# Memory attention with its query products on token partitions, three units ahead, and merge gates among its last units

**Profiler page.** How to read it: one execution, slowest core, us unless ns; L and a number is a source line. 1 busy time by engine, 2 the same in 40 slices (tenths; PEclk the granted TensorE clock), 3 DMA queues, 4 the chain that set the end, 5 groups by cost and what they waited for, 6 DMA issues and landing times.

```text
span 2919.1 us, 46197 instructions; the slowest of 8 cores (2912.7 to 2919.1 us)
## 1 busy us (share of the span) xinstructions
PE 2855.9 (98%) x15689; PEld 1414.8 (48%) x16002; DVE 1034.2 (35%) x1852; ACT 1240.5 (42%) x2126; POOL 206.9 (7%) x298
## 2 busy tenths in 40 slices
PE   6999999999999999999999999999999999999999
PEld 3555555444454444444445555554444444444444
DVE  3344444223453422122213444441335544221111
ACT  5577777233451432134116777761425314310110
POOL 1211000001000001010000000000110000000000
PEclk9999999999999999999999999999999999999999
DMA  7899602426353645584652312213454526544222
GB/s 162 95 123 128 69 12 34 68 36 87 54 105 45 199 119 145 164 204 127 142 93 31 47 25 34 34 25 57 65 66 59 101 52 212 125 131 166 94 80 101
DMA packets 306563, 271.31 MB, mean 93 GB/s; under 512 B 112122, under 2 KB 259232, under 8 KB 306336
## 3 DMA queue, kind: packets, MB, share of 16 engines
q0 software_dynamic: 169312, 153.65, 32.2%
q1 hardware_dynamic: 136096, 114.33, 15.4%
q10 hardware_dynamic: 928, 0.35, 0.0%
HBM read 293.99 MB, written 50.86 MB: 118 GB/s over the span
## 4 chain that ended last, share of the span: by engine, by line
PE 95%; issue 2%; ACT 1%; DMA 1%; DVE 1%; ACTq 0%; DVEq 0%; POOL 0%; POOLq 0%
PE bank L1038 76%; PE bank_tr L1038 6%; PE bank L1114 4%; PE bank L1098 4%; PE bank L946 3%; DMA W<-w_in 1%; PE bank_tr L1065 1%; PE bank L1102 0%; ACT sq L1205 0%; ACT pb L1239 0%; PE bank_tr L946 0%; PE bank L1053 0%; ACTq L1149 0%; ACT tmp L1229 0%; DVE tmp L1451 0%
## 5 line engine op out<-in xcount | busy, mean ns | idle before, releaser
L1038 PE MATMUL bank<-R,W 128*128 128x512 bf16 x4190 | 1001.9, 379 | 6.7
L1038 PEld LDWEIGHTS bank<-R,W 128*128 128x128 bf16 x4320 | 417.0, 98 | 471.6 <-issue 3.1
L1239 ACT ACTIVATE pb<-bank,bias_all,key_scale 128x512 bf16<-128x512 f32 (+3 forms) x640 | 440.1, 711 | 170.0 <-PE bank L1098 103.5
L1038 PE MATMUL bank<-VYC,W 128*128 128x512 bf16 (+1 forms) x1580 | 360.6, 370 | 1.2
L1038 PE MATMUL bank<-R,VYC 128*128 128x512 bf16 x1452 | 327.1, 379 | 1.1
L1245 ACT ACTIVATE tmp<-bank 128x512 f32<-128x512 f32 x192 | 114.6, 597 | 449.2 <-PE bank L1038 449.0
L1269 ACT ACTIVATE tmp<-bank 128x512 f32<-128x512 f32 x176 | 104.9, 597 | 465.3 <-PE bank L1038 465.1
L1494 DVE TENSOR_TENSOR VYC<-bank,tmp 128x512 bf16<-128x512 f32 x176 | 121.5, 692 | 458.6 <-PE bank L1038 390.1
L1038 PEld LDWEIGHTS bank<-VYC,W 128*128 128x128 bf16 x1600 | 156.4, 98 | 177.1 <-issue 1.8
L1114 PE MATMUL bank<-VYC,pb 128*128 128x129 bf16 x2176 | 229.1, 220 | 8.1 <-DVE tmp L1394 4.7
L1114 PEld LDWEIGHTS bank<-VYC,pb 128*128 128x128 bf16 x2176 | 171.5, 98 | 133.9 <-issue 8.8
(11 more groups left out here) (129 smaller groups left out, 2428.9 us busy)
## 6 DMA issues: line engine op xcount, KB each, us to landing
W<-w_in POOLq DMA_DIRECT2D x63, 512.0 KB, 7.8
xt<-x SPq DMA_DIRECT2D x52, 512.0 KB, 6.4
Q<-out SPq DMA_DIRECT2D x64, 256.0 KB, 3.3
out<-Q SPq DMA_DIRECT2D x64, 256.0 KB, 3.1
VYC<-w_fg POOLq DMA_DIRECT2D x24, 512.0 KB, 6.8
W<-w_fo POOLq DMA_DIRECT2D x24, 512.0 KB, 4.4
W<-w_fu POOLq DMA_DIRECT2D x22, 512.0 KB, 6.3
VYC<-w_fu POOLq DMA_DIRECT2D x22, 512.0 KB, 3.8
```

Of the source, the lines that this page charges most:

```text
L1038: m = nc.tensor.matmul(out, lhsT=l, rhs=r, start=(i == 0), stop=(i == len(pairs) - 1))
L1239: act(out=pbs[place[step]][:, c0:512], in_=bank[place[("qk", k)]][:, c0:512], func=AF.Exp, scale=key_scales(h, j // 4)[:, j % 4:j % 4 + 1] ...
```

**Old kernel.**

| | before |
|---|---|
| time, median of 3 runs | 2920.67 us |
| time of the profiled execution | 2920.66 us |
| its span on the slowest core | 2919.1 us |
| spans of the 8 cores | 2912.7 to 2919.1 us |
| TensorE busy with matmuls (PE) | 2855.9 us, 98% |
| weight loads (PEld) | 1414.8 us, 48% |
| ScalarE (ACT) busy | 1240.5 us, 42% |
| VectorE (DVE) busy | 1034.2 us, 35% |
| chain that ended last | PE 95%, issue 2%, ACT 1%, DMA 1%, DVE 1% |

**Computes.**

```python
def rms_norm(x, g):
    xf = x.astype(jnp.float32)
    y = xf * lax.rsqrt(jnp.mean(xf * xf, axis=-1, keepdims=True) + EPS)
    return (y * g.astype(jnp.float32)).astype(x.dtype)

def memory_cross_attention(q, mem_n, w_mem_kv, q_g, k_g):   # 4 heads of 256 channels
    ...
    q = rms_norm(q, q_g)
    k = rms_norm(k, k_g)
    logits = jnp.einsum('bshd,bmhd->bhsm', q, k,
                        preferred_element_type=jnp.float32) / math.sqrt(XA_HEAD_DIM)
    p = jax.nn.softmax(logits, axis=-1).astype(v.dtype)
    return jnp.einsum('bhsm,bmhd->bshd', p, v).reshape(b, s, XA_WIDTH)

merged = (jax.nn.sigmoid(ga) * (y_conv @ w_br_conv[l])
          + jax.nn.sigmoid(gb) * (y_fox @ w_br_fox[l])
          + jax.nn.sigmoid(gc) * (y_xa @ w_br_xa[l]))
```

**Patch.** Each query product now has 128 tokens on the partitions and the 256 channels of a head in the columns; a bank holds two token blocks. `ACTIVATE` with `accum_out` squares it and sums each row, so the `ss` step of the queries and its matmuls are gone; the logarithm and exponential are taken of four columns; the scaling writes token rows, and a new DMA transpose (`qtr`) turns them into the layout that the logits read. The query gain is multiplied into the key gain. Products and norm of a unit stand three units ahead of its logits, those of the first three units among the last chunks of the convolution's merge. The gates of the first token blocks of the attention's merge are placed between its last four units, with the first two projections.

```diff
@@ -229,7 +229,7 @@
 
 def xq_norm(b, hx, T):
     k = ("xq", b, hx, T)
-    return [("ss", k), ("rln", k), ("rs", k)] + [("kqn", ("xq", b, hx, c, T)) for c in range(2)]
+    return [("rln", k), ("rs", k)] + [("kqn", ("xq", b, hx, c, T)) for c in range(2)] + [("qtr", k)]
 
 
 def order_xa(b):
@@ -239,8 +239,8 @@
     out = []
     for n in range(1, len(seq) + 2):
         chunk = []
-        if n < len(seq):
-            chunk += xq_products(b, *seq[n])
+        if n + 2 < len(seq):
+            chunk += xq_products(b, *seq[n + 2]) + xq_norm(b, *seq[n + 2])
         if 0 <= n - 1 < len(seq):
             for mc in range(2):
                 k = (b,) + seq[n - 1] + (mc,)
@@ -250,8 +250,6 @@
             for q in range(4):
                 chunk += [("xpv", k + (q,)), ("xrec", k + (q,)), ("xnorm", k + (q,))]
             chunk.append(("xtr", k))
-        if n < len(seq):
-            chunk += xq_norm(b, *seq[n])
         out.append(chunk)
     return out
 
@@ -318,10 +316,13 @@
         chunks += order_first_head(b) + fox[:-1] + [merge[0][:2]] + fox[-1:] + [merge[0][2:]]
         chunks += merge[1:28] + [[("xload", ("m", b, 0)), ("xload", ("m", b, 1))]] + merge[28:]
         merge = order_merge(b, "conv")
-        chunks += weave(merge[:28], order_mem(b), 1) + weave(merge[28:], [xq_products(b, 0, 0), xq_norm(b, 0, 0)], 1)
+        chunks += weave(merge[:26], order_mem(b), 1)
+        chunks += weave(merge[26:], [part for T in range(3) for part in (xq_products(b, 0, T), xq_norm(b, 0, T))], 1)
         xa, merge = order_xa(b), order_merge(b, "xa")
-        chunks += xa[:-2] + merge[:1] + xa[-2:-1] + merge[1:2] + xa[-1:]
-        chunks += [[("xload", ("2", b, t)) for t in range(5)]] + [merge[2], merge[4], merge[3]] + merge[5:]
+        gate, proj = [m[:2] for m in merge], [m[2:] for m in merge]
+        chunks += xa[:-4] + gate[0:2] + xa[-4:-3] + gate[2:4] + xa[-3:-2] + [proj[0], gate[4]] + xa[-2:-1]
+        chunks += [proj[1], gate[5]] + xa[-1:] + [[("xload", ("2", b, t)) for t in range(5)]]
+        chunks += [proj[2], gate[6], proj[4], proj[3], gate[7]] + proj[5:8] + merge[8:]
 
         wo = order_wo(b)
         chunks += wo[:10] + weave(order_ffn_in(b, 0), wo[10:], 5)
...
@@ -517,16 +518,15 @@
             if k not in begun:
 
                 if k[0] == "xq":
-                    ring = mm_ring["mk"] if first_slot(k) else ("all", range(8))
+                    ring = ("early", (4, 5, 6, 7)) if first_slot(k) else ("all", range(8))
                 else:
                     ring = ("any", range(7)) if k[1] == "xa" else mm_ring.get(k[0], ("P", (0, 1, 2, 3)))
                 at_ = next_of(*ring) if ring[0] in IN_TURN else soonest_free(ring[1])
                 take(("mm", k), "bank", at_, mm_frees[k[0]](k))
                 begun.add(k)
         elif kind == "ss":
-            ring = {"kq": ("S", (0, 1, 2)), "mk": ("mss", (6,)), "xq": ("mss", (6,))}[k[0]]
-            late = k[0] == "xq" and not first_slot(k)
-            take(step, "bank", soonest_free(range(8)) if late else next_of(*ring), ("rln", k))
+            ring = {"kq": ("S", (0, 1, 2)), "mk": ("mss", (6,))}[k[0]]
+            take(step, "bank", next_of(*ring), ("rln", k))
         elif kind == "tr":
             take(step, "bank", TR, ("tre", k))
         elif kind == "wf" and k[1] == 0:
...
@@ -772,9 +793,18 @@
         def key_scales(h, T):
             return key_scale[:, (h % 2) * NT + T * 4:(h % 2) * NT + T * 4 + 4]
 
-        def xq_tile(hx):
-            c0 = 8192 + (hx % 2) * 4096
-            return VYC[:, c0:c0 + 4096].rearrange("p (a b) -> p a b", a=2)
+        def xq_tile(k):
+
+            c0 = 8192 + place[("xqd", k)] * 1024
+            return VYC[:, c0:c0 + 1024]
+
+        def xq_rows(k):
+            s = place[("xqt", k)]
+            return xnbs[s][:] if s < 2 else VYC[:, 14336:15360]
+
+        def xq_sums(k):
+            s = place[("sq", k[:3] + (0,) + k[3:])]
+            return xss[:, 4 * s:4 * s + 4]
 
         def tcols(T):
             return slice(T * 512, (T + 1) * 512)
@@ -860,6 +890,15 @@
                     c0 = V_END + (hx * 4 + T) * 1024
                     nc.sync.dma_start_transpose(out=VYC[:, c0:c0 + 1024].rearrange("p (a b) -> p a b", a=8),
                                                 in_=yx_tile(k)[0]).then_inc(s_xtr[s], 16)
+                elif kind == "qtr":
+                    e.wait_ge(*at("kqn", k[:3] + (1,) + k[3:]))
+                    e.wait_ge(*at("mm", ("proj", "fox", k[1], 7, 3)))
+                    free = before[("xqd", k)]
+                    if free:
+                        e.wait_ge(*at(*free))
+                    s, value = qtr_value[k]
+                    nc.sync.dma_start_transpose(out=xq_tile(k).rearrange("p (a b) -> p a b", a=8),
+                                                in_=xq_rows(k)).then_inc(s_qtr[s], 16)
                 elif kind == "yload":
                     b, hb, half, tl = k
                     r0 = b * S + (hb * 8 + tl) * 128
...
@@ -1032,6 +1070,17 @@
                             e.wait_ge(*transposed(("2", k[1], k[2] * 8 + k[4] * 4 + 3)))
                         elif what == "fo":
                             e.wait_ge(*at("fmul", (k[1], k[2], NF - 1, k[4] // 4)))
+                    if what == "xq":
+                        _, b, hx, c, T = k
+                        w = chunks_of(k)[0]
+                        e.wait_ge(s_w[w_place[w]], w_value[w])
+                        for i in range(2):
+                            t0 = T * 512 + (2 * c + i) * 128
+                            for kc in range(KC):
+                                m = nc.tensor.matmul(out[:, i * 256:(i + 1) * 256], lhsT=H(b)[:, kc, t0:t0 + 128],
+                                                     rhs=chunk_tile(w)[:, kc, :], start=(kc == 0), stop=(kc == KC - 1))
+                        m.then_inc(sem["mm"], 1)
+                        continue
                     for i in range(first, end):
                         l, r, c = pairs[i]
                         e.wait_ge(s_w[w_place[c]], w_value[c])
@@ -1041,10 +1090,8 @@
                 elif kind == "ss":
                     if k[0] == "kq":
                         tiles, n = [("sq", k)], 512
-                    elif k[0] == "mk":
+                    else:
                         tiles, n = [("sq", k + (c,)) for c in range(2)], NMEM
-                    else:
-                        tiles, n = [("sq", k[:3] + (c,) + k[3:]) for c in range(2)], 512
                     e.wait_ge(s_ones, 2)
                     for tile in tiles:
                         e.wait_ge(*at(*tile))
@@ -1118,9 +1165,10 @@
                 elif kind == "xqk":
                     b, hx, T, mc = k
                     e.wait_ge(*at("kqn", ("mk", b, hx, 1)))
-                    e.wait_ge(*at("kqn", ("xq", b, hx, 1, T)))
-                    group(bank[place[step]], [(xa_kT[:, 2 * hx + c, mc * 128:(mc + 1) * 128],
-                                               xq_tile(hx)[:, c, tcols(T)]) for c in range(2)], sem["xqk"])
+                    e.wait_ge(*turned_xq(("xq", b, hx, T)))
+                    xq = xq_tile(("xq", b, hx, T)).rearrange("p (t c n) -> p c t n", t=4, c=2)
+                    group(bank[place[step]], [(xa_kT[:, 2 * hx + c, mc * 128:(mc + 1) * 128], xq[:, c])
+                                              for c in range(2)], sem["xqk"])
                 elif kind == "xpv":
                     b, hx, T, q = k
                     e.wait_ge(*at("xvones", b))
@@ -1200,12 +1248,32 @@
                 elif kind == "sq":
                     n = NMEM if k[0] == "mk" else 512
                     e.wait_ge(*at("mm", k))
+                    if k[0] == "xq":
+                        _, b, hx, c, T = k
+                        if free:
+                            e.wait_ge(*at(*free))
+                        if first_slot(k) and T == 0 and c == 0:
+                            e.wait_ge(*at("ss", ("mk", b, 3)))
+                        else:
+                            e.wait_ge(sem["sq"], nth[step] - 1)
+                        sums = xq_sums(("xq", b, hx, T))
+                        for i in range(2):
+                            m = act(out=sqs[c][:, i * 256:(i + 1) * 256],
+                                    in_=bank[place[("mm", k)]][:, i * 256:(i + 1) * 256], func=AF.Square,
+                                    accum_out=sums[:, 2 * c + i:2 * c + i + 1])
+                        m.then_inc(sem["sq"], 1)
+                        continue
                     if free:
                         e.wait_ge(*at(*free))
                     act(out=sqs[place[step]][:, 0:n], in_=bank[place[("mm", k)]][:, 0:n], func=AF.Square).then_inc(
                         sem["sq"], 1)
                 elif kind == "rln":
                     n = NMEM if k[0] == "mk" else 512
+                    if k[0] == "xq":
+                        sums = xq_sums(k)
+                        e.wait_ge(*at("sq", k[:3] + (1,) + k[3:]))
```

(64 more changed lines are left out.)

**Predicted.** The prediction took TensorE to bound the kernel, with PE never waiting in the memory attention. Sum: 2920.7 - 13.8 + 1.9 - 2.2 + 1.0 = 2907.6 us; predicted 2907.5 us, range 2902 to 2914 us.

**After the run.** New time over old: 1.0055, so slower.

The changed kernel takes 2938.88 us (median of 5 runs; the kernel before beside it 2921.84 us). The ratio is 1.0055, 95% interval 1.0041 to 1.0069. The profiled run took 2938.34 us. The spans of the cores are 2924.4 to 2936.7 us, their median 2928.8 us; before, the median was 2915.6 us. In some runs one die or both ran at a lower clock; the medians include such runs, the ratios leave them out, and for the last experiment, where all three runs were of this kind (median 3073.63 us), the die at full clock is compared.

What follows compares the result with a forecast made beforehand.

Steps and rivals of the forecast that it cites:

- The step that failed: Memory attention: PE never waits, so only work taken off it shortens the stage; transfers, longer lead, eviction forms lie beside.
- Its own way to end slower: Query products at 0.120 us each give back 12 us, waits on transposes and table switches 5 us; about 2924 us.
- The removed matmuls: Memory attention: two ones matmuls summing squares go, 0.43 us for each of 32 units, 13.8 us saved.
- The 256-column products: Query products as 32 matmuls of 256 columns: 3.46 to 3.52 us per unit, 1.9 us added in all.
- The rival price of 0.120 us per matmul: Query products with fresh weight loads cost what the key products' row divides out to, giving back 12 us.
- Hand-over: Between key products and first unit: the three-unit lead removes 2.2 us of PE waiting for DVE.
- The end of the stage: Projection of the last 512 tokens follows the last unit more closely: 0.5 us per sequence, 1.0 us added.
- the gates between the last units: Attention's last units: gates placed between them keep PE fed there; no separate gain in the sum.

Runs made afterwards that it cites:

- the last experiment: Changed kernel with the query scaling multiplying by ones and waiting only for its own product's squares; spans 2901.0 to 2909.8 us on the die at full clock.

**Why the prediction was wrong.**

**The main cause.** Forecast were 2907.5 us (2902 to 2914), measured 2938.88 us. The kernel became slower because the query products wait for a PSUM bank. The change puts the query norm in front of the attention's steps in the list, so the banks of one unit's products are the first to be freed and the next products take them. From the last product to the freed bank it takes 2.6 us on the chip (785.5 to 788.11: squares with row sums, logarithm, exponential, first scaling), while TensorE has 1.74 us of logits and value matmuls. The trace has 24 such waits, 21.3 us in all. With the norm alone moved behind the attention's steps the kernel took 2911.32 us instead of 2938.88 (ratio to the kernel before 0.9966 instead of 1.0055). With order and banks kept and only the wait of the scaling for the root taken away (queries not normalized), a die at full clock had spans of 2901.0 to 2909.8 us instead of 2925.6 to 2936.7. With the order kept and the products given banks that an exponential frees, TensorE waited 0.52 and 0.62 us for the exponential instead, and the ratio to the kernel before was 1.0025; so it is the order that makes the banks late, whichever of them the products take.

**The step that failed.** The prediction said that only work taken off TensorE shortens the stage and that "the transfers, the longer lead and the changed eviction forms lie beside it". It took from the trace before that TensorE never waits there, and carried that over to a new order. It priced each engine's load, and read the diff's move of the norm as a matter of the lead alone. It never set the chain that frees a bank (2.6 us) against TensorE's work up to the bank's reuse (1.74 us), and so had no term for the 24 waits, 21.3 us. Its own way to end slower, about 2924 us, had 12 us for dearer products and 5 us for waits on transposes and table switches in their place; the dearer products did not come, and no logits waited for a transpose. A lead of three units hides the delay until the logits use the queries; it does nothing for the bank that the products leave.

**The removed matmuls: right.** The 13.8 us for 32 pairs of matmuls with ones came off; without the new wait a unit takes 5.28 us instead of 5.63.

**The 256-column products: right, and slightly cheaper.** Expected were 3.52 us for a unit, measured 3.49 us against 3.46 before, 1.0 us in all instead of 1.9. The spacing is 3.49 us / 32 = 109 ns. The Trainium skill, "TensorE: Matmul & The Clock Gate", section "Back-to-back issue gap", gives N/2.4 + 2.5 ns for isolated matmuls at full clock, which is 109 ns for 256 columns; the trace agrees. For a stream with weight loads that section of the Trainium skill has about 131 ns at 512 columns, and there this case differs: in the kernel before, 16 products of 512 columns took 3.46 us, 216 ns each, and the measurement decides. The rival price of 0.120 us per matmul did not come true: it divided a busy time that holds the end of each row of 16 matmuls. Where 16 of the query products stand alone, they are 1.91 us busy, 0.119 us each, but take 1.75 us from start to start.

**The waits cost more than their rows.** A wait of 0.85 us lengthens the unit by 6.24 - 3.49 - 1.74 = 1.01 us, as the last matmul's 0.273 us counts as busy and is not overlapped by a next one. Over 24 waits that is 0.16 x 24 = 4 us. The Trainium skill, "TensorE: Matmul & The Clock Gate", section "Single matmul latency", gives (398 + N)/2.4 ns at full clock, 273 ns for 256 columns, and the trace has 273 ns; as the profile's matmul ends are modelled, that is no independent test, but the 1.01 us are measured from start to start.

**Hand-over and end.** The 2.2 us wait in front of the first logits went, as forecast. The end of the stage was put at 1.0 us of waits; it has about 2.0 to 2.4 us of waits for transposes on the different cores, where the kernel before had 0 to 0.4 us, on one core 1.3 us. That term had the right mechanism and was too small.

**The sum again, for the median core:** -13.8 (matmuls with ones) + 21.3 (waits) + 4 (what they cost beyond their rows) - 2.2 (hand-over) + 2 (end) + 1 (products) = +12 us, measured 2928.8 - 2915.6 = +13.2 us. The slowest core has more: one wait of 2.3 us in the SwiGLU block, and more stretches at half clock. VectorE was late there because it stood 13.29 us idle for a transpose of `R` in front of that multiplication; no run took that transfer away, so what brings it about stays open.

**What the gates between the last units do.** The prediction said that they keep TensorE fed, and gave them no gain in its sum. With the norm behind and the gates in their old place the kernel took 2924.61 us, with them in between 2911.32 us. With three units of lead the products run out early, and without the gates TensorE stood 1.46 us waiting for the transpose of a unit's queries and 2.98 us for that of a unit's result.

**What to carry to other kernels.**

When a step is moved ahead in a list that sets the order on every engine, write down for each buffer it frees the chain up to the release and the bottleneck engine's own work until the reuse. If all banks turn over once per iteration, a longer lead for the data does not lengthen the time a bank has. Put the evictions whose banks are wanted next first on each engine, and what is only needed units later behind them; and where a pipeline drains, see what is left beside its last units.

**What the hardware showed that was not expected.**

A wait of TensorE can cost more than itself, and its length does not decide it. With the norm behind and the gates in their old place, TensorE waited 2.98 us once for a transpose; after it the granted clock was 0.52, and eight 512-column matmuls took 3.21 us instead of 1.73. On another core of the same run a wait of 3.01 us for the same transpose had no such sequel; eight took 846.54 - 844.82 = 1.72 us, at a granted clock of 1.00:

```profile
844.82 1.89 PE L1087 MATMUL bank<-VYC,W 128*128 128x512 bf16 x8 [3.01 <-DMA VYC<-VYC]
846.54 1.03 PE L986 MATMUL bank<-VYC,Q 128*128 128x512 bf16 x4
```

On the slowest core of the changed kernel a wait of 2.31 us was followed by the lower clock (0.61 over the first eight matmuls), and these took 1285.44 - 1282.65 = 2.79 us:

```profile
1282.65 3.00 PE L1087 MATMUL bank<-R,W 128*128 128x512 bf16 x8 [2.31 <-DVE VYC L1576]
1285.44 4.23 PE L1087 MATMUL bank<-R,VYC 128*128 128x512 bf16 x16
```

A granted clock of 0.50 is 1.2 GHz and 1.00 is 2.4 GHz; 0.52 and 0.61 are stretches mostly at the lower level. What decides whether such a wait is followed by it, no run here shows. After the many waits of 0.85 us the products ran at full clock: 32 of them in 3.49 us each time.

A square with a row sum is two instructions on ScalarE: 0.38 us for 256 columns and 0.19 us to read the accumulator. Four of them stand where two squares of 0.60 us stood.
